# Layer 0's heads: rows broadcast by DMA, n row summed by GpSimd, two heads inside V's second half, output groups begun among the last heads

**Trace summary.** One profiled execution on the slowest core, in us unless ns is written; L12 is line 12 of the kernel. 1 busy time (PEld: TensorE's weight loads), 2 busy tenths in 40 slices (PEclk: granted clock), 3 DMA queues, 4 the chain that ended last, 5 costly groups with the idle time before them and its releaser, 6 DMA issues.

```text
span 614.0 us, 10494 instructions; the slowest of 8 cores (609.7 to 614.0 us)
## 1 busy us (share of the span) xinstructions
PE 588.6 (96%) x3997; PEld 530.3 (86%) x3997; DVE 443.2 (72%) x846; ACT 360.4 (59%) x681; POOL 71.6 (12%) x82
## 2 busy tenths in 40 slices
PE   1999999999999899999999999999999999999996
PEld 1999988887887699999999999988869999999663
DVE  3853698824436787898888777787748899999573
ACT  3467456344334366776666455656756877777563
POOL 0040000500001331000000012324404200000000
PEclk9999999999999999999999999999989999999999
DMA  8992248432440058998777566775416789993361
GB/s 233 323 330 93 69 116 240 124 115 91 138 124 15 0 148 187 299 327 243 209 211 222 172 202 179 231 226 168 129 35 181 230 260 309 338 327 137 138 241 38
DMA packets 31626, 113.57 MB, mean 185 GB/s; under 512 B 3560, under 2 KB 4024, under 8 KB 31576
## 3 DMA queue, kind: packets, MB, share of 16 engines
q1 hardware_dynamic: 31432, 112.37, 59.9%
q10 hardware_dynamic: 144, 0.53, 0.3%
HBM read 110.78 MB, written 2.33 MB: 184 GB/s over the span
## 4 chain that ended last, share of the span: by engine, by line
PE 82%; DVE 8%; issue 4%; POOL 2%; DMA 2%; ACT 2%; SPq 0%; POOLq 0%; ACTq 0%; DVEq 0%
PE psum L882 33%; PE psum L883 15%; PE psum L829 7%; PE psum L830 7%; PE psum L831 7%; DVE ring_lo L1311 3%; PE psum L1101 2%; PE psum L1103 2%; PE psum L1102 2%; PE psum L1110 2%; DMA raw<-in_weights 1%; DMA raw<-in_xm 1%; PE psum L1047 1%; POOL rope_a L794 1%; POOL probs_b L362 1%
## 5 line engine op out<-in xcount | busy, mean ns | idle before, releaser
L882 PE MATMUL psum<-xa,ring_hi 128*128 128x448 f32 (+1 forms) x864 | 245.5, 360 | 1.4 <-DVE q_t L1408 0.8
L883 PE MATMUL psum<-xa,ring_lo 128*128 128x224 f32 (+1 forms) x864 | 214.8, 249 | 0.0
L882 PEld LDWEIGHTS psum<-xa,ring_hi 128*128 128x128 f32 x864 | 162.2, 188 | 8.9 <-DVE ring_lo L1311 1.3
L1311 DVE TENSOR_TENSOR ring_lo<-raw,ring_hi 128x1024 fp32r<-128x1024 f32 x108 | 132.3, 1230 | 45.9 <-ACT ring_hi L440 45.7
L883 PEld LDWEIGHTS psum<-xa,ring_lo 128*128 128x128 f32 x864 | 165.3, 191 | 0.0
L440 ACT ACTIVATE ring_hi<-raw 128x1024 fp32r<-128x1024 f32 x108 | 113.0, 1053 | 56.5 <-PE psum L831 36.3
L1311 DVE TENSOR_TENSOR ring_lo<-raw_late,ring_hi 128x1024 fp32r<-128x1024 f32 x68 | 83.0, 1229 | 6.5 <-ACT ring_hi L440 6.4
L440 ACT ACTIVATE ring_hi<-raw_late 128x1024 fp32r<-128x1024 f32 x68 | 71.3, 1056 | 10.5 <-DMA raw_late<-in_weights 5.1
L882 PE MATMUL psum<-hid_hl,ring_hi 128*128 128x448 f32 x176 | 55.6, 374 | 0.0
L883 PE MATMUL psum<-hid_hl,ring_lo 128*128 128x224 f32 x176 | 46.6, 265 | 0.0
L829 PE MATMUL psum<-wk_hi,ring_hi 128*128 128x264 f32 x112 | 33.7, 301 | 12.8 <-DVE wk_lo L1343 12.3
(11 more groups left out here) (360 smaller groups left out, 1072.4 us busy)
## 6 DMA issues: line engine op xcount, KB each, us to landing
raw<-in_weights SPq DMA_DIRECT2D x100, 512.0 KB, 4.9
raw_late<-in_weights SPq DMA_DIRECT2D x68, 512.0 KB, 5.3
raw_last<-in_weights SPq DMA_DIRECT2D x12, 512.0 KB, 8.2
x_stats<-in_x_rows SPq DMA_DIRECT2D x7, 512.0 KB, 13.7
raw<-in_xm SPq DMA_DIRECT2D x7, 512.0 KB, 5.2
raw_early<-in_weights SPq DMA_DIRECT2D x4, 512.0 KB, 14.6
raw<-in_xt SPq DMA_DIRECT2D x4, 512.0 KB, 10.3
raw_early<-in_xt SPq DMA_DIRECT2D x2, 512.0 KB, 12.3
```

What stands on the lines that cost most here:

```text
L882: pe.matmul(out[:, 0:2 * n], hi, x[:, k, :, c0:N0], start=first, stop=False)
L883: return pe.matmul(out[:, 0:n], lo, x[:, k, 0, c0:N0], start=False, stop=last)
L1311: dve.tensor_tensor(lo, x, hi.bitcast(F32), ALU.subtract).then_inc(w_lo, 1)
```

**Timings so far.**

| what | value |
|---|---|
| time, median of 3 (lowest to highest) | 615.09 us (614.66 to 616.47) |
| span of the profiled execution, slowest core | 614.0 us |
| spans of the eight cores | 609.7 to 614.0 us |
| busy PE / DVE / ACT / POOL | 588.6 / 443.2 / 360.4 / 71.6 us |
| mean granted TensorE clock, core 1 | 0.996 |
| head stage on TensorE (first score to first output product) | 183.4 to 213.0 us |

**Computes.**

```python
def mlstm_chunk(state, q, k, v, logi, logf):
    c, n, m = state
    ...
    w = jnp.exp(dmat - m_t[..., None])
    s_in = jnp.exp(m_inter - m_t)
    qk = jnp.einsum('bhtd,bhsd->bhts', qf, kf) * w
    num = jnp.einsum('bhts,bhse->bhte', qk, vf) + s_in[..., None] * jnp.einsum('bhtd,bhde->bhte', qf, c)
    den = jnp.sum(qk, axis=-1) + s_in * jnp.einsum('bhtd,bhd->bht', qf, n)
    h = num / jnp.maximum(jnp.abs(den), jnp.exp(-m_t))[..., None]
    ...
    c_new = decay[..., None, None] * c + jnp.einsum('bhs,bhsd,bhse->bhde', wl, kf, vf)
    n_new = decay[..., None] * n + jnp.einsum('bhs,bhsd->bhd', wl, kf)
    return (c_new, n_new, m_new), h

def mlstm_out(h, o, g_head, w_out):
    hn = h * lax.rsqrt(jnp.mean(h * h, axis=-1, keepdims=True) + EPS)
    hn = hn.transpose(0, 2, 1, 3).reshape(B, S, A_V) * g_head
    return (jax.nn.sigmoid(o) * hn) @ w_out
```

**Modification.** The broadcasts over the partitions of the rows b - m and s_in, which TensorE made with a selector matrix per head, come by DMA, once for all heads; the decays of all heads are then made during V's first half. The n row, which TensorE made with 14 products over the keys, is replaced by a sum over the tiles on GpSimd, of which TensorE makes columns as before. The scores of all heads and the products of heads 0 and 1 stand between the blocks of V's second half. Each head has its own two PSUM banks. Output groups 0 to 3 are taken in parts of k among the last heads' work; groups 4 to 7 follow whole. The filler products `unused` are no longer called.

```diff
 def num_bank(hd):
-    return 4 + 2 * (hd % 2)
+    return 2 * hd
...
 @block.scalar
+            act.dma_start(cs[:], a["cs_in"]).then_inc(cs_ld, 16)
+            act.wait_ge(lact, 1)
+            for hd in range(HA):
+                act.dma_start(bcn[0:HT, hd, :], nm[hd:hd + 1, :].unsqueeze(1).to_broadcast([1, HT, N0])).then_inc(bc_ld, 16)
+                act.dma_start(bcs[:, hd, :], sir[hd:hd + 1, :].unsqueeze(1).to_broadcast([1, P, N0])).then_inc(bc_ld, 16)
...
+            for b in range(4):
+                split_to(up_to(AT["wv", b] + AHEAD))
+                if b == 1:
+                    decays()
...
+            split_to(up_to(AT["wv", 5] + AHEAD))
+            head_squares(0)
+            split_to(up_to(AT["wv", 6] + AHEAD))
+            head_squares(1)
+            gated_round(0)
+            split_to(up_to(AT["wv", 7] + AHEAD))
+            gated_round(1)
...
+            head_squares(2)
+            head_squares(3)
+            gated_round(2)
+            gated_round(3)
...
 @block.gpsimd
+            def key_rows():
+                pool.wait_ge(pre_root, 1)
+                pool.wait_ge(root, 2)
+                for t in range(PRE_T):
+                    if t:
+                        pool.wait_ge(k_row, 2 * t - 1)
+                    pool.wait_ge(kwd, t + 1)
+                    pool.tensor_scalar((kwt if t else kwr)[:], kw[:, t, :], rmsp[:, t:t + 1], None, ALU.mult).then_inc(k_row, 1)
+                    if t:
+                        pool.wait_ge(k_row, 2 * t)
+                        pool.tensor_tensor(kwr[:], kwr[:], kwt[:], ALU.add).then_inc(k_row, 1)
...
 @block.tensor
-                        for s in range(PRE_T):
-                            pe.matmul(psum[0:2, 4, :], rms2[:, s, :], kwh[:, s, :], start=s == 0, stop=False)
-                            m = pe.matmul(psum[0:1, 4, :], rms2[:, s, 0:1], kwl[:, s, :], start=False, stop=s == PRE_T - 1)
-                        m.then_inc(n_row, 1)
...
-                        pe.wait_ge(n_ev, 1)
+                        pe.wait_ge(k_row, 2 * PRE_T - 1)
...
-                pe.matmul(psum[:, 2 + u, 0:N0], sel[:, hd, :], nm[:], start=True, stop=True)
-                pe.matmul(psum[:, 2 + u, N0:2 * N0], sel[:, hd, :], sir[:], start=True, stop=True).then_inc(pre_d, 1)
...
+                    if half == 1 and b == 0:
+                        head_scores()
+                    if half == 1 and b == 1:
+                        head_products(0)
+                        head_products(1)
+                    if half == 1 and b == 2:
+                        head_transpose(0)
...
+            def out_part(js, ks):
+                for j in js:
+                    p = AT["wo", j]
+                    ready(p)
+                    if ks[0] == 0:
+                        pe.wait_ge(cupd, 2 * (j // 2) + 2)
+                    hi, lo = blocks(p, P)
+                    for k in ks:
+                        pe.wait_ge(x_lo[1], k + 1)
+                        m = wide(psum[:, j, :], hi[:, k, :], lo[:, k, :], xb, k, 0, k == 0, k == KD - 1)
+                    if ks[-1] == KD - 1:
+                        m.then_inc(used, 1)
+
+            head_transpose(1)
             pe.wait_ge(ktm_ev, 3)
+            state_update(0)
+            head_products(2)
+            head_products(3)
+            state_update(1)
+            out_part((0, 1), range(0, 4))
+            head_transpose(2)
+            out_part((2, 3), range(0, 4))
+            head_transpose(3)
+            out_part((0, 1), range(4, 6))
             state_update(2)
+            out_part((2, 3), range(4, 6))
             state_update(3)
+            out_part(range(4), range(6, KD))
...
-            for j in range(N_WO):
-                if j in (0, 2):
-                    pe.wait_ge(cupd, 2 * HA - 2 + j)
-                group(G_WO + j, AT["wo", j], xb, 1 if j == 0 else None, 0)
+            for j in range(4, N_WO):
+                group(G_WO + j, AT["wo", j], xb, None, 0)
...
 @block.vector
+            split_to(up_to(AT["wv", 4] + AHEAD))
             for hd in range(HA):
+                head_probs(hd)
+            split_to(up_to(AT["wv", 5] + AHEAD))
+            head_den(0)
+            head_norm(0)
+            head_den(1)
+            split_to(up_to(AT["wv", 6] + AHEAD))
+            head_norm(1)
+            head_gate(0)
+            split_to(up_to(AT["wv", 7] + AHEAD))
+            head_gate(1)
+            dve.wait_ge(used, AT["wv", 7] + 1)
+            for hd in (2, 3):
+                dve.tensor_copy(cp[:, hd, :], psum[:, 4 + hd, 0:DV + 1]).then_inc(c_ev_late, 1)
+            head_state(0)
+            head_den(2)
+            head_den(3)
+            head_norm(2)
+            head_state(1)
+            head_norm(3)
+            head_gate(2)
+            head_gate(3)
             head_state(2)
             head_state(3)
```

More of the change, by code:

```diff
@@ L199, in _build @@
     warm = sb("warm", [P, 1])
+    sq_at = base[0]
     sq = sb("squares", [P, 2, N0])
@@ L207, in _build @@
     (wkh, wkl), e = region(stage0, ("wk_hi", [P, KD, 2, WK_W], F32R), ("wk_lo", [P, KD, 2, WK_W], F32R))
[L208 to L211, removed]
+    (gt,), _ = region(stage0, ("g_hl", [P, 2, 2, KD, 256], F32R))
+    gth, gtl = gt[:, :, 0, :, :], gt[:, :, 1, :, :]
+    (pw, hn, gated, den, fac), e1 = region(
+        stage0, ("probs", [P, HA, 336], F32), ("h_normed", [P, 2, 2, DV], F32), ("gated", [P, 4, N0], F32),
         ("den", [P, HA, 6, 2], F32), ("junk", [P, DV], F32))
+    assert e1 <= stage0 + 2 * KD * 256 * 4
     (kw,), e2 = region(e, ("k_pre", [P, PRE_T, 512], F32))
@@ L217, in _build @@
     (xst,), _ = region(e2, ("x_stats", [P, PRE_T, D], F32))
-    (cp, cs), _ = region(e2, ("c_prompt", [P, HA, DV + 1], F32), ("c_sample", [P, HA, DV + 1], F32))
+    (cp, cs), ec = region(e2, ("c_prompt", [P, HA, DV + 1], F32), ("c_sample", [P, HA, DV + 1], F32))
+    (bcn, bcs, arg, qs), e8 = region(ec, ("row_b_m", [P, HA, N0], F32), ("row_s_in", [P, HA, N0], F32), ("arg", [P, HA, 336], F32),
+                                     ("q_scaled", [P, HA, 336], F32))
     (li, lf, ss), e4 = region(e2 + PRE_T * 2048, ("pre_logi", [HA, PRE], F32), ("pre_logf", [HA, PRE], F32),
                               ("pre_decay", [HA, PRE + 1], F32))
-    assert e4 <= e3
+    assert e4 <= e3 and e8 <= e3
     (qt, kt, os_), e5 = region(e3, ("q_t", [P, HA, N0], F32), ("k_t", [P, HA, N0], F32), ("o_gate", [P, KD, N0], F32))
@@ L234, in _build @@
         ("gates_abs", [P, NTILE, 4], F32), ("gates_36", [P, NTILE, GT_COLS], F32))
-    (nrow, rms2), _ = region(xb_at + 10 * N0 * 4, ("n_row", [2, 512], F32), ("rms_hl", [P, PRE_T, 2], F32R))
+    (kwr,), _ = region(xb_at + 10 * N0 * 4, ("k_row", [P, 512], F32))
+    (kwt,), _ = region(sq_at, ("k_row_t", [P, 512], F32))
     (nm, sir), _ = region(xb_at + 14 * N0 * 4, ("b_minus_m", [HA, N0], F32), ("s_in", [HA, N0], F32))
@@ L290, in _build @@
     lch, lact, lcol_t, lcol_ev, ktm_ev = (sem(x) for x in ("local_chain", "local_act", "lcol_t", "lcol_ev", "ktm_ev"))
-    first_d, n_row, n_ev = sem("first_half_d"), sem("n_row_d"), sem("n_row_ev")
+    first_d, k_row, bc_ld, c_ev_late = sem("first_half_d"), sem("k_row_d"), sem("row_bc_ld"), sem("c_ev_late")
     g_done, gt_hi, gt_lo, v_ev, c_ev = (sem(x) for x in ("g_done", "gt_hi", "gt_lo", "v_ev", "c_ev"))
@@ L544, in _ @@
                 act.wait_ge(*((g_done, b + 1) if b < KD - 1 else (used, AT["xm", PRE_T - 1] + 1)))
[L545 to L563, removed]
@@ L566, in decays @@
[L566 to L571, removed]
+                act.activation(gth[:, :, b, :], psum[:, b, :].rearrange("p (a n) -> p a n", a=2), ACT.Copy, scale=gain(MIX0, b))\
+                    .then_inc(gt_hi, 1)
@@ new lines, in _, with decays @@
+            act.dma_start(cs[:], a["cs_in"]).then_inc(cs_ld, 16)
[3 more added lines that the diff above has]
+                act.dma_start(bcs[:, hd, :], sir[hd:hd + 1, :].unsqueeze(1).to_broadcast([1, P, N0])).then_inc(bc_ld, 16)
+            def decays():
+                act.wait_ge(lcol_ev, 1)
+                act.wait_ge(argd, 2)
+                for hd in range(HA):
+                    act.activation(arg[0:HT, hd, 0:N0], arg[0:HT, hd, 0:N0], ACT.Exp, bias=lcol[0:HT, 0, hd:hd + 1]).then_inc(expd, 1)
+                    act.activation(arg[0:HT, hd, N0:336], arg[0:HT, hd, N0:336], ACT.Exp, bias=lcol[0:HT, 1, hd:hd + 1]).then_inc(expd, 1)
@@ L585, in gated_round @@
                     act.activation(xbh[:, k, :], gated[:, k % 4, :], ACT.Copy).then_inc(x_hi[1], 1)
[L587 to L595, removed]
+            for b in range(4):
+                split_to(up_to(AT["wv", b] + AHEAD))
+                if b == 1:
+                    decays()
+            act.wait_ge(used, AT["wv", 3] + 1)
+            for hh in range(2):
+                act.activation(cp[:, hh, :], psum[:, 2 + hh, 0:DV + 1], ACT.Copy).then_inc(c_ev, 1)
+            split_to(up_to(AT["wv", 5] + AHEAD))
[5 more added lines that the diff above has]
+            gated_round(1)
```

(182 more changed lines are left out.)

23 lines of the change are left out of this document (removed).

**Forecast.** Around layer 0's heads the kernel was taken as bound by TensorE at full granted clock. Saving 11 us, less 3.5 and 1 us given back, left about 6.5 to 7 us: 608.2 us predicted, range 604.5 to 612.5 us.

**Effect.** The kernel now needs 3.0% more time.

The changed kernel takes 633.97 us (633.16 to 634.53) against 615.36 us (614.66 to 616.47) in the same runs: a ratio of 1.0295, 95% interval 1.0271 to 1.0319, so about 18 us slower. Ratios and intervals compare only executions in which neither half of the chip's cores ran slower at a lower granted clock. In the profiled execution after, the slowest core is core 7; both kernels are compared there.

What follows compares the result with a forecast made beforehand.

Steps and rivals of the forecast that it cites:

- move other work to engines with slack: Around layer 0's heads, the change was to take work out of TensorE's chain, fill waits and shift work to less busy engines.
- TensorE's 11 us saved: In layer 0's head stage, broadcasts, filler products, filled waits and the n row together were to take 11 us from TensorE's chain.
- three terms of work: TensorE work removed around layer 0's heads: broadcasts of rows 3.8 us, filler products about 1.7 us, the n row 3.3 us.
- filled waits: TensorE's short waits in the head stage, about 2.2 us all together, which output products could fill.
- VectorE's queue of residuals: After the last state update, VectorE starts late with four groups queued; eight take 18 us, so TensorE waits 3.5 us.
- sum of 6.5 to 7 us: Net gain: 11 us saved less 3.5 and 1 us given back, kept by the TensorE-bound stages behind.
- too large 3.5 us: The wait taken before the first feed-forward group, from VectorE's late residuals.
- 1 us for VectorE's copy and chains: VectorE's copy of the late state before the third head's products, and its chains inside V, cost perhaps 1 us.
- GpSimd's sum: Thirteen 512-column operations need about 32 us from 120.2 us, ending near 153 us, before TensorE wants them at 165 us.
- The price named for it: Were GpSimd's operations more than twice as slow, TensorE would stall up to 15 us and the kernel take about 624 us.

**Why the prediction was wrong.**

**The main cause.** The change was forecast at 608.2 us and took 634.0 us. The step that failed is that the broadcasts merely "move other work to engines with slack": TensorE's 3.8 us of broadcast products were taken off, and the eight DMAs in their place were given no time and no wait at all. Each copies one row, which lies in one SBUF partition, to 112 or 128 partitions. Together they write 860 KB and ran from 143.8 to 177.5 us, 25 GB/s. The rows were wanted during V's first half, and in the programs of ScalarE and VectorE weight blocks and V's copy stood behind them: TensorE waited 7.8 and 12.6 us, and this is the main cause of the slower kernel. The Trainium skill's page SBUF — State Buffer, section "Door 1: The DMA port swizzle", says that the rate of a transfer goes by how many of 16 ports its partitions reach, and gives 27.6 GB/s for partitions 0 to 3, which share one port. The trace agrees: 23 to 31 GB/s while almost only the rows moved. By the page's figure alone, 860 KB would be estimated at 31 us; 33.7 us were measured.

**What shows it.** With only the source changed to HBM, the same eight copies landed in 3.1 us each instead of 15.4 us and the kernel took 607.95 us, 0.9882 of the time before. With SBUF as source but read across all partitions (other values), it took 608.53 us. With the rows broadcast by TensorE again it took 613.55 us. Issued by GpSimd, so that ScalarE was not blocked, it took 633.48 us: the last row landed at 177.5 us all the same. So the time was lost to the landing of rows that were read from one partition, neither to the number and size of the copies nor to their issue.

**The clock, left out.** In the changed kernel TensorE waited, the granted clock fell from 1.00 to means of 0.60 to 0.71 between 161 and 195 us (the levels are 2.4 and 1.2 GHz), and the work behind the waits ran partly at the lower one. The stage is 24.2 us longer than with the rows from HBM, the waits account for 19.8 us, and 4.4 us are left. The lower clock, estimated at some 5 us from the busy times and clocks of these stretches, is enough for them; with the rows from HBM the clock was 1.00 in the whole stage. The Trainium skill's page TensorE: Matmul & The Clock Gate, section "What's actually happening", has this as a gate that recent activity holds open. The fall behind the long waits agrees; a fall without a wait is told in the last section.

**TensorE's 11 us saved: right as a sum, not term by term.** With the rows from HBM, V's first to the first feed-forward product took 77.1 us, 11.3 us less than the 88.4 us before; the forecast had 11 less 1. Its three terms of work were 8.8 us (3.8 for the broadcasts, 1.7 for the fillers, 3.3 for the n row), and filled waits 2.2 us. TensorE's waits in the stage went only from 2.3 to 1.8 us, so the work fell by nearly 11 us; the fillers alone were 2.2 us from start to start. That the two misses cancel is luck.

**VectorE's queue of residuals: right in kind, 3.5 us forecast, 2.5 us measured.** Output groups 0 to 3 end together, and VectorE works off eight residuals behind them. These rows of the changed kernel are 2.22 us apart and without idle time, where before they were 2.51 us apart and held back by TensorE:

```profile
234.72 0.38 DVE L1649 TENSOR_TENSOR h<-h,psum 128x224 f32<-128x224 f32 x1
...
236.94 0.38 DVE L1649 TENSOR_TENSOR h<-h,psum 128x224 f32<-128x224 f32 x1
```

TensorE waits 2.5 us for the last two parts of the input, inside the first feed-forward group and not before it, in every kernel with the split. On some cores the clock falls right after these waits. With the rows from HBM, core 5 (the slowest), by stretch:

```profile
221.00:230.00 9.00, 6.47 (x31) 5.43 (x30) 7.84 (x13) 7.84 (x13) 2.29 (x2) 0.81 0.72 211
230.00:240.00 10.00, 10.00 (x65) 9.58 (x64) 5.04 (x9) 4.48 (x9) 0.00 (x0) 1.00 1.04 233
```

Nine us at 0.81 are, as an estimate, some 1.7 us. In that execution all eight cores had the 2.5 us of waits, but the clock from 225 to 235 us was 0.67 to 0.83 on cores 0, 1, 5 and 7, which spanned 604.8 to 606.1 us, and 1.00 on the other four, which spanned 602.0 to 602.9 us; why only some fall was not tried. On core 5, -11.3 + 2.5 + 1.7 = -7.1 us, and the ratio 0.9882 is -7.3 us. The forecast's sum of 6.5 to 7 us fits this kernel by luck in part: its too large 3.5 us stands in for the clock that it left out. Its 1 us for VectorE's copy and chains was 1.8 us of waits (1.2 + 0.6), inside the 77.1 us.

**GpSimd's sum, named as the strongest way to a slower time: it did not come.** Its thirteen operations ran from 118.5 to 141.8 us, 23 us where 32 us were forecast by scaling another operation with its width, and ended 19 us before TensorE took the result at 160.5 us. (The price named for it was too low too: at twice 32 us from 120.2 us the sum would end near 184 us, 19 us after the 165 us, not 15.)

```profile
118.51 3.06 POOL L794 TENSOR_SCALAR k_row<-k_pre,pre_rms 128x512 f32<-128x512 f32 x1
...
140.46 1.30 POOL L797 TENSOR_TENSOR k_row<-k_row,k_row_t 128x512 f32<-128x512 f32 x1
```

The search for what could go wrong priced the new engine work and passed by the new transfers, behind which two engines' programs wait.

**A later loss, not forecast.** In the changed kernel TensorE waits 1.9 us more at 268 us, which it does not in the kernel before. The chain of waits, 240 to 310 us, runs through the queue of the weight loads: five stores and copies (the first is L400) and then a load that lands 13.12 us after its issue.

```profile
246.97 1.15 DVE ring_lo L1337
...
248.50 0.43 SPq L400
...
253.03 13.12 DMA raw_late<-in_weights
```

Why it is late here and not before was not tried. With the rows from HBM or from TensorE this wait is absent, with GpSimd's issue it is 2.2 us. On core 7 the stage's 12.9 us and the waits of 2.5 and 1.9 us make 17.3 of the 21.6 us by which its span grew; the rest lies later and was not traced apart, though the clock was 0.90 there from 270 to 280 us. The slowest core's time grew by less, as before the change another core (core 1, 614.0 us) was the slowest of its profiled execution.

**The split of the output groups: hardly a gain in the total.** With the rows from TensorE and the groups whole the kernel took 614.12 us, with the split 613.55 us, with overlapping intervals. Behind V's last product the split saves 6.6 us (33.5 against 40.1 us) and gives 2.5 us back in waits in the first feed-forward group. The clock falls in both kernels, at different places: with the groups whole from 200 to 210 us, to 0.66 to 0.83 on all eight cores, and not behind the stage; with the split not there, but from 225 to 235 us, to 0.66 to 0.83 on five of eight. The slowest core is one on which it falls. The median core gained more, 1.5 us on average over the executions compared (608.8 against 610.4 us). What each fall is worth was not measured apart.

**What to carry to other kernels.**

Price every new transfer by its source as well as its bytes: a broadcast out of one SBUF partition ran at 25 GB/s here, while the same bytes from HBM or across partitions landed in a fifth of the time or less. Then look at what stands behind the wait on it in each engine's program: here it was every weight block and V's copy, so that a 34 us transfer "off the path" became 20 us of TensorE's idle time. Work that fills one gap can return as a queue on the next engine: the output groups that were split among the heads saved 6.6 us behind V, and of it 0.6 us, not clear of the noise, was left in the total.

**What the runs showed of the hardware.**

- While the DMA engines moved 27 GB/s they were counted 78% busy (161 to 169 us of the changed kernel), and two 512 KB weight blocks took 8.4 us (median) to land, where 4.9 us is the median of the kernel before. Here a high busy share did not mean many bytes moved.
- ScalarE's issue of such a DMA took 0.61 us at first and 3.56 to 4.37 us from the fourth on, with the earlier ones under way from the slow source; with the rows from HBM each took 0.34 to 0.45 us, and on GpSimd's queue, from the same slow source, 0.54 to 0.76 us.
- After the same 2.5 us of waits the granted clock fell on some cores and not on others of one execution: with the rows from HBM to 0.67 to 0.83 on four (225 to 235 us), and stayed at 1.00 on four. The four on which it fell spanned 1.9 to 4.1 us more than the others.
- The granted clock fell without a wait. With the rows broadcast by TensorE ahead of V's products of the state (a run of products that read 4 partitions only), it fell behind them while TensorE was busy throughout; core 0 of that kernel:

```profile
146.00:149.00 3.00, 3.00 (x17) 2.38 (x15) 2.62 (x5) 1.21 (x4) 0.00 (x0) 0.83 0.38 129
149.00:155.00 6.00, 6.00 (x22) 5.07 (x22) 1.22 (x1) 1.66 (x3) 0.00 (x0) 0.52 0.10 41
155.00:160.00 5.00, 5.00 (x28) 3.86 (x27) 2.26 (x5) 1.20 (x3) 0.00 (x0) 1.00 0.31 105
```

  Six us at 0.52 cost, as an estimate, some 3 us. From 149 to 155 us it was 0.72 on core 1 and 1.00 on core 2 of the same execution, which ran the same products. The kernel before ran such products spread among full ones and kept 1.00. That the few partitions are the reason was not tried.
